# New places in a hand-written schedule: a recurrence that begins inside the end of the pass before, and two input tiles loaded in halves

## What was changed

Four edits, none of which adds or drops a matmul or an element-wise instruction.

1. `PLACES[16]`: the pieces of the recurrence on tile 15 are placed from -1.66 on, that is behind `down(15, 7)` and ahead of `gu(16, 0)`; later pieces of the pass move up too. `hg(4)` goes to the POOL queue in pass 15.
2. `PLACES[15]`: all eight `op(3, .)` and `fin o` come before `down(15, 7)`, and the eight `or(3, .)` before it in the list; `sq f` of tile 16 stays behind it.
3. `PLACES[12]`, `[13]`, `[14]`: other places for most pieces.
4. Tiles 0 and 1 are loaded by 4 DMAs of 1 MB (4 chunks each) instead of 16 of 256 KB; ACT's squares wait for the half. The first weight load waits on POOL for the first half of tile 0, the next four for the second half.

PE's order around the end of pass 15, read off the list. Before: down(15,6), op 0 to 4, down(15,7), op 5 to 7, fin o, fin f(16), gu(16,0), yend(15), gu(16,1) to gu(16,4), fin mx(15), gu(16,5), gu(16,6), lp(15,0). After: down(15,6), op 0 to 7, fin o, down(15,7), yend(15), fin f(16), gu(16,0), gu(16,1), fin mx(15), gu(16,2), gu(16,3), lp(15,0), gu(16,4), gu(16,5), lp(15,1). DVE's order after: or(3, 0 to 7), yr(15, 0 to 2), nr f(16), yr(15, 3 and 4), gu(16,0), yr(15, 5 to 7), gu(16,1), nr mx(15), gu(16,2). ACT's after: down(15,7), sq f 0 to 4, yn(15), sq f 5 to 7, fin f(16).

```diff
     12: {
-        "yr": [2.31, 2.6, 2.6, 6.29, 6.69, 6.88, 7.66, 9.55], "zst": [5.25, 6.61, 7.61, 10.63], "sq mx": [3.9, 4.52,
-        6.47, 7.33, 7.33, 10.11, 10.38, 10.5], "fin mx": [11.7], "nr mx": [12.02, 12.75, 13.99, 14], "hst": [16],
-        "lp": [16.8, 18.07, 18.12, 18.15], "cv": [17.41, 18.16, 19.69, 20.2, 21.75, 21.76, 23.7, 24.03], "xb": [18.4,
...
+        "yr": [-2.4, 2.31, 2.6, 6.29, 6.69, 6.88, 7.66, 8.05], "zst": [4.45, 6.81, 9.21, 10.83], "sq mx": [3.9, 4.55,
+        6.6, 7.51, 7.51, 10.43, 10.72, 10.84], "fin mx": [11.7], "nr mx": [12.02, 12.49, 12.75, 14], "hst": [17.5],
+        "lp": [16.8, 18.07, 18.12, 18.15], "cv": [17.41, 18.16, 19.49, 20, 21.75, 21.76, 23.7, 24.03], "xb": [18.6,
...
     15: {
-        "yr": [-0.89, -0.75, .01, .58, .71, .71, 2.16, 2.16], "zst": [-0.54, -0.49, 10.69, 16.78], "sq mx": [.3, .83,
-        1.18, 1.18, 1.18, 2.08, 2.08, 2.08], "fin mx": [3.9], "nr mx": [3.8, 3.85, 4.18, 4.73], "hst": [4], "lp": [6,
-        7.11, 8.68, 11.38], "cv": [8.6, 8.71, 8.8, 10.81, 11.81, 12.8, 13.31, 15], "xb": [10.2, 11.4, 13.3, 15.9],
-        "lg": [10.4, 12.6, 14, 16.9], "lm": [11.05, 13, 15.09, 18.31], "ix": [10.8, 12.1, 14.14, 18.82], "ls": [11.65,
-        13.78, 15.82, 19.79], "hs": [15.8, 17.8, 21.1, 23.3], "yend": [-1.69], "yn": [-0.89], "hg": [7.7], "q":
-        [10.45, 10.52, 11.07, 11.6], "k": [12.8], "v": [19.35], "hl": [21.1], "sc": [12.9, 13.9, 16.9, 17.9, 18.7, 20,
-        22, 23], "ex": [13.85, 14.22, 17.34, 18.41, 20.99, 21.26, 22.1, 24.18], "nm": [14.76, 15.76, 18.56, 19.56,
-        20.46, 21.76, 24.16, 24.76], "tr": [15.77, 17.94, 21, 21.39, 23.27, 23.56, 24.25, 25.24], "pv": [21.38, 22.88,
-        24.28, 26.28], "gp": [10.51, 19.7, 19.7, 22.6], "yc": [22.1, 22.22, 22.45, 23.35], "sq ln": [22.95, 23.45,
-        23.55, 23.95], "fin ln": [24.45], "nr ln": [25.76, 26.35], "sq la": [26.67, 26.67, 26.67, 26.67], "fin la":
-        [27.07], "nr la": [27.38, 28.68], "zg": [14.2], "op": [28.29, 28.7, 28.78, 28.87, 28.87, 29.3, 29.53, 29.73],
-        "fin o": [29.9], "or": [29.74, 29.74, 29.74, 29.74, 30.69, 30.69, 30.69, 30.69], "sq f": [29.9, 29.9, 30.5,
-        30.5, 30.5, 30.5, 30.5, 30.5], "fin f": [30.7], "nr f": [30.7, 30.9, 30.9, 30.9]},
+        "yr": [-1.29, -1.15, -0.39, .18, .31, 1.76, 1.76, 1.81], "zst": [-8, -3.49, 12.48, 12.49], "sq mx": [.68, .73,
+        1.08, 1.08, 1.8, 1.98, 1.98, 2.08], "fin mx": [3.6], "nr mx": [3.9, 3.95, 4.3, 4.89], "hst": [6.9], "lp":
+        [6.2, 6.91, 8.88, 11.58], "cv": [6.7, 6.81, 8.9, 11.11, 11.91, 12.41, 12.9, 15.1], "xb": [8, 11.2, 13.1,
+        15.7], "lg": [8.7, 11.6, 14, 16.3], "lm": [9.05, 13, 15.09, 18.31], "ix": [7.7, 12, 14.04, 18.52], "ls":
+        [9.65, 13.18, 15.82, 18.79], "hs": [13.9, 16.5, 17.5, 18.8], "yend": [-1.19], "yn": [-1.19], "hg": [7], "q":
+        [10.45, 10.52, 11.07, 11.6], "k": [12.2], "v": [19.15], "hl": [21.8], "sc": [12.9, 13.9, 16.9, 17.5, 18.7, 20,
+        22, 23], "ex": [13.85, 14.62, 17.34, 18.01, 20.66, 20.99, 22.1, 24.18], "nm": [14.96, 15.56, 18.66, 19.66,
+        20.56, 21.16, 24.26, 24.26], "tr": [16.17, 16.35, 21.36, 21.94, 23.24, 23.44, 25.53, 25.53], "pv": [21.58,
+        23.03, 24.38, 26.32], "gp": [10.41, 19.6, 20.5, 22.5], "yc": [22.4, 22.52, 22.75, 23.65], "sq ln": [23.35,
+        23.44, 23.53, 24.32], "fin ln": [25.05], "nr ln": [25.86, 27.35], "sq la": [26.47, 26.67, 26.67, 26.67],
+        "fin la": [27.67], "nr la": [27.38, 28.36], "zg": [15.5], "op": [28.11, 28.15, 28.17, 28.17, 28.29, 28.53,
+        28.53, 28.66], "fin o": [28.96], "or": [28.41, 28.42, 28.43, 28.45, 28.46, 28.96, 28.97, 28.99], "sq f":
+        [29.29, 29.31, 29.33, 29.35, 29.36, 29.52, 29.55, 29.71], "fin f": [30], "nr f": [30.51, 30.52, 30.53, 30.55]},
     16: {
-        "yr": [.11, .21, .41, .9, 1.5, 1.5, 2.3, 2.5], "zst": [2.41, 8.28, 18.6, 21.35], "sq mx": [.4, .45, 1.57,
-        2.74, 2.83, 2.83, 2.84, 3.95], "fin mx": [4.7], "nr mx": [4, 4.29, 4.86, 4.86], "hst": [6.1], "lp": [6.6,
-        8.59, 9.56, 12.37], "cv": [8.11, 8.2, 9.73, 10.14, 11.11, 11.46, 12.61, 13.01], "xb": [8.27, 10.69, 13.5,
-        14.51], "lg": [10.3, 11.5, 14.3, 18.4], "lm": [10.75, 12.25, 15.45, 19.25], "ix": [10.6, 11.93, 15.78, 18.4],
-        "ls": [10.65, 12.35, 16.65, 20.46], "hs": [12.7, 16.19, 20.52, 20.7], "yend": [.02], "yn": [.11], "hg":
-        [4.61], "q": [10.7, 11.26, 12.36, 12.36], "k": [10.9], "v": [14.76], "hl": [6.53], "sc": [12.5, 13.12, 15.75,
-        16.77, 18.4, 19.63, 21.76, 22.18], "ex": [13.35, 14.45, 16.65, 17.65, 19.65, 20.25, 22.65, 22.95], "nm":
-        [14.26, 14.78, 17.69, 19.35, 20.49, 20.92, 23.4, 24.76], "tr": [16.37, 16.64, 18.87, 20.07, 21.97, 22.87,
-        24.17, 24.27], "pv": [17.28, 21.58, 24.08, 25.68], "gp": [20.3, 20.79, 21.08, 21.22], "yc": [21.79, 22.71,
-        23.32, 23.32], "sq ln": [23.48, 23.84, 24.31, 24.35], "fin ln": [26.25], "nr ln": [25.06, 26.15], "sq la":
-        [26.32, 26.39, 27.39, 27.59], "fin la": [28.77], "nr la": [26.81, 28.05], "zg": [27.38], "op": [29.8, 30.3,
-        30.9, 30.9, 30.9, 30.9, 30.9, 30.9], "fin o": [30.9], "or": [28.29, 28.37, 28.94, 29.03, 29.58, 29.58, 29.68,
-        30.63], "sq f": [30.9, 30.9, 30.9, 30.9, 30.9, 30.9, 30.9, 30.9], "fin f": [30.9], "nr f": [30.7, 30.7, 30.7,
-        30.85]},
+        "yr": [-1.44, -1.14, -1.04, -0.44, -0.04, .16, .36, .76], "zst": [-0.64, 6.27, 6.92, 26.66], "sq mx": [.02,
+        .4, .47, .97, 1.15, 1.15, 1.53, 1.63], "fin mx": [1.77], "nr mx": [1.09, 1.51, 1.92, 1.93], "hst": [1.81],
+        "lp": [3.44, 5.84, 6.67, 6.91], "cv": [4.75, 4.84, 6.47, 6.88, 7.8, 8.05, 8.85, 10.25], "xb": [5.31, 7.73,
+        9.84, 11.35], "lg": [6.21, 8.04, 10.14, 13.74], "lm": [7.59, 8.08, 10.29, 14.88], "ix": [7.14, 7.87, 11.22,
+        14.74], "ls": [7.29, 8.72, 11.58, 15.91], "hs": [8.19, 9.16, 12.76, 15.61], "yend": [-1.66], "yn": [-1.55],
+        "hg": [-2.51], "q": [9.49, 10.25, 11.15, 11.25], "k": [11.28], "v": [15.05], "hl": [15.06], "sc": [11.69,
+        12.51, 14.95, 15.97, 17.41, 18.74, 20.87, 21.3], "ex": [13.24, 14.54, 15.84, 17.14, 19.54, 19.54, 21.54,
+        21.74], "nm": [13.45, 14.77, 16.59, 18.55, 19.29, 20.72, 23.5, 23.97], "tr": [16.03, 16.86, 18.36, 20.06,
+        22.26, 22.96, 23.66, 23.86], "pv": [18.27, 20.62, 23.17, 24.9], "gp": [19.78, 19.85, 20.39, 21.02], "yc":
+        [20.63, 21.58, 22.23, 23.5], "sq ln": [21.17, 22.03, 25.01, 25.26], "fin ln": [26.44], "nr ln": [24.92,
+        26.07], "sq la": [25.42, 26.1, 26.1, 26.24], "fin la": [27.37], "nr la": [25.71, 25.98], "zg": [24.3], "op":
+        [29.09, 29.19, 29.19, 29.19, 29.33, 29.39, 30.31, 30.69], "fin o": [30.8], "or": [27.89, 28.5, 28.59, 28.97,
+        29.11, 29.11, 29.29, 30], "sq f": [30.8, 30.8, 30.8, 30.8, 30.8, 30.8, 30.8, 30.8], "fin f": [30.91], "nr f":
+        [30.1, 30.7, 30.7, 30.86]},
...
@@ -779,7 +778,7 @@
                 if kind == "f":
                     src = x_of(t)[:, m, :]
                     if t <= M0:
-                        ac.wait_ge(*S["xld%d%d" % (t % 2, m)][t])
+                        ac.wait_ge(*S["xld%d%d" % (t % 2, m if t > 1 else m // 4 * 4)][t])
                     else:
                         ac.wait_ge(*S["ob"][t - 13, m])
                 elif kind == "mx":
@@ -1287,8 +1286,9 @@
                 po.dma_start(out=z_save[128 * n:128 * (n + 1), cols], in_=xs[13 + n][:, cols]).then_inc(*S["xcp"](n, m))
 
             po.dma_start(out=ident[:], in_=ident_d[:, :]).then_inc(*S["c_idn"]("ident"))
+            po.wait_ge(*S["xld00"][0,])
             cast_load(0)
-            po.wait_ge(*S["xld05"][0,])
+            po.wait_ge(*S["xld04"][0,])
             for u in range(1, NSLOT):
                 cast_load(u)
             po.dma_start(out=wgb[:].rearrange("p a b -> p (a b)"), in_=wg_d[:, :]).then_inc(*S["c_wg"]("wgb"))
@@ -1370,6 +1370,10 @@
                     sp.wait_ge(*S["zst%d%d" % (t % 2, m // 2)][t - 2])
                 sp.dma_start(out=x_of(t)[:, m, :], in_=xs[t][:, NT * m:NT * (m + 1)]).then_inc(*S["xld%d%d" % (t % 2, m)](t))
 
+            def xload_half(t, m):
+                sp.dma_start(out=X[t][:, m:m + 4, :].rearrange("p a b -> p (a b)"),
+                             in_=xs[t][:, NT * m:NT * (m + 4)]).then_inc(*S["xld%d%d" % (t, m)](t))
+
             def zst(t, q):
 
                 sp.wait_ge(*S["yb"][t, 2 * q + 1])
@@ -1398,10 +1402,9 @@
             sp.dma_start(out=vec[:], in_=vecs_d[:, :]).then_inc(*S["c_vec"]("vec"))
             does = {"gu": gu, "down": down, "lp": lp, "gp": gp, "q": q, "k": k_, "v": v, "op": op, "xload": xload,
                     "zst": zst, "hst": hst, "hs": hs}
-            for p in order[:8]:
-                xload(*p[1:])
-            for m in range(8):
-                xload(1, m)
+            for t in range(2):
+                for m in (0, 4):
+                    xload_half(t, m)
             sp.dma_start(out=table[:], in_=table_d[:, :]).then_inc(*S["c_tab"]("table"))
```

9 lines of the change are left out of this document (3 added, 6 removed), and 54 rows, old and new, of the table PLACES.

## The program it belongs to

```python
for l in range(DEPTH):
    x = x + 0.5 * rms_norm(swiglu(rms_norm(x, ffn1_pre_g), ffn1_w_gu, ffn1_w_down), ffn1_post_g)
    y = hybrid_mixer(rms_norm(x, mix_pre_g), w_in, ...)
    x = x + rms_norm(y, mix_post_g)
    x = x + 0.5 * rms_norm(swiglu(rms_norm(x, ffn2_pre_g), ffn2_w_gu, ffn2_w_down), ffn2_post_g)
```

## Baseline

| what | us |
|---|---|
| median of 3 runs | 2686.65 |
| fastest, slowest of 3 | 2684.96, 3070.58 |
| the profiled execution's own time | 2684.93 |
| its span on the slowest core (core 1) | 2683.4 |
| spans of the other cores | 2662.9 to 2678.6 |
| PE busy in that span | 2562.7 (96%) |
| DVE, ACT busy | 1544.6, 1449.2 |
| mean granted clock, by core | 0.982 to 0.985 |

### Its profile

How to read it: one execution, slowest core, us unless ns; L and a number is a source line. 1 busy time by engine, 2 the same in 40 slices (tenths; PEclk the granted TensorE clock), 3 DMA queues, 4 the chain that set the end, 5 groups by cost and what they waited for, 6 DMA issues and landing times.

```text
span 2683.4 us, 41741 instructions; the slowest of 8 cores (2662.9 to 2683.4 us)
## 1 busy us (share of the span) xinstructions
PE 2562.7 (96%) x12120; PEld 1152.6 (43%) x12120; DVE 1544.6 (58%) x2468; ACT 1449.2 (54%) x2425; POOL 216.1 (8%) x262
## 2 busy tenths in 40 slices
PE   6999999999999999999999999999999999799797
PEld 2444444444444444444444444444444344244343
DVE  3330776465646465655555766766855666477352
ACT  3122585546463637373646585776764657457421
POOL 1110000000000000000000000012222212000000
PEclk9999999999999999999999999999999999899898
DMA  9976567676868676767877665556466665356344
GB/s 203 171 148 140 146 157 194 175 190 169 203 165 212 166 215 165 213 184 228 204 220 201 200 189 187 177 163 192 159 195 198 191 189 182 110 186 195 98 151 132
DMA packets 178971, 480.50 MB, mean 179 GB/s; under 512 B 27904, under 2 KB 36224, under 8 KB 175808
## 3 DMA queue, kind: packets, MB, share of 16 engines
q1 hardware_dynamic: 136800, 356.67, 43.1%
q0 software_dynamic: 41952, 121.16, 21.8%
HBM read 454.72 MB, written 93.06 MB: 204 GB/s over the span
## 4 chain that ended last, share of the span: by engine, by line
PE 82%; DMA 6%; DVE 5%; issue 3%; ACT 3%; SPq 0%; DVEq 0%; ACTq 0%; POOL 0%; POOLq 0%
PE ps L573 23%; PE ps L579 23%; PE ps L603 22%; PE ps L559 8%; PE ps L619 2%; DMA s_ring<-bd 2%; PE ps L591 1%; DMA s_X<-xs 1%; DMA s_ring<-bwin 1%; PE ps L634 1%; PE ps L692 1%; DVE s_hnf L1020 1%; PE ps L682 1%; DVE s_y L980 0%; DVE s_ycat L1128 0%
## 5 line engine op out<-in xcount | busy, mean ns | idle before, releaser
L573 PE MATMUL ps<-s_hnf,s_ring 128*128 128x512 bf16 x3168 | 766.3, 384 | 19.8 <-DVE s_hnf L1020 10.7
L579 PE MATMUL ps<-s_hnf,s_ring 128*128 128x512 bf16 x3168 | 755.2, 382 | 0.0
L603 PE MATMUL ps<-s_act,s_ring 128*128 128x512 bf16 x2992 | 669.7, 380 | 8.3 <-DMA s_ring<-bd 7.3
L741 ACT ACTIVATE s_sg<-ps 128x512 f32<-128x512 f32 x396 | 235.4, 595 | 513.2 <-PE ps L573 502.7
L966 DVE SCALAR_TENSOR_TENSOR s_sg<-s_sg,ps 128x512 f32<-128x512 f32 x396 | 271.2, 685 | 409.9 <-ACT s_sg L741 401.3
L573 PEld LDWEIGHTS ps<-s_hnf,s_ring 128*128 128x128 bf16 x3168 | 308.0, 98 | 406.4 <-issue 56.4
L579 PEld LDWEIGHTS ps<-s_hnf,s_ring 128*128 128x128 bf16 x3168 | 311.9, 98 | 378.9 <-issue 10.5
L603 PEld LDWEIGHTS ps<-s_act,s_ring 128*128 128x128 bf16 x2992 | 291.5, 98 | 364.1 <-issue 20.3
L972 DVE TENSOR_TENSOR s_act<-ps,s_sg 128x512 bf16<-128x512 f32 x374 | 258.8, 692 | 74.9 <-PE ps L579 49.3
L559 PE MATMUL ps<-s_hnm,s_ring 128*128 128x512 bf16 x832 | 194.9, 380 | 8.9 <-DVE s_hnm L1020 4.9
L795 ACT ACTIVATE s_sqn<-s_X 128x512 bf16<-128x512 f32 x256 | 156.4, 625 | 78.7 <-DVE s_X L983 49.8
(11 more groups left out here) (163 smaller groups left out, 2198.1 us busy)
## 6 DMA issues: line engine op xcount, KB each, us to landing
s_ring<-bgu SPq DMA_DIRECT2D x286, 512.0 KB
s_ring<-bd SPq DMA_DIRECT2D x208, 352.0 KB
s_ring<-bwin SPq DMA_DIRECT2D x114, 256.0 KB
s_X<-xs SPq DMA_DIRECT2D x96, 256.0 KB, 4.4
z_save<-s_X SPq DMA_DIRECT2D x32, 512.0 KB, 6.0
s_ring<-wgu POOLq DMA_DIRECT2D x22, 512.0 KB
bgu<-s_ring SPq DMA_DIRECT2D x22, 512.0 KB, 8.4
bgu<-wgu POOLq DMA_DIRECT2D x22, 512.0 KB, 9.1
```

The lines of the kernel that those rows point to most:

```text
L573: ins = pe.matmul(bg[:], lhsT=w[:, kk * 256:kk * 256 + 128], rhs=hnf[s % 2][:, kk, :], start=(kk == 0), stop=(kk == 7))
L579: ins = pe.matmul(bu[:], lhsT=w[:, kk * 256 + 128:kk * 256 + 256], rhs=hnf[s % 2][:, kk, :], start=(kk == 0), stop=(kk == 7))
L603: ins = pe.matmul(bank[:], lhsT=w[:, kk % HJ * 128:(kk % HJ + 1) * 128], rhs=act_of(s, kk), start=(kk == 0), stop=(kk == NJ - 1))
L741: ac.activation(out=sg[n % 2][:], in_=ps[2 * (n % 2)][:], func=AF.Tanh, scale=0.5).then_inc(*S["sig"](s, j))
```

## A guess before measuring

PE was taken as busy nearly without a break in passes 3 to 14, the rest many small waits around passes 15 and 16; 5.0 + 0 + 6.0 + 3.7 + 2.0 + 1.0 = 17.7 us off 2684.9 gave 2667 us, range 2653 to 2688.

## Timing with the edit

The kernel now needs 0.87% less time.

The changed kernel takes 0.9913 of the time of the kernel before, 95% interval 0.9897 to 0.9928, which is 23 us less and within 2%. The runs compared took 2657.7, 2660.3, 2661.2 and 2663.9 us; the profiled one is that of 2661.2. (Some runs of both kernels have one die at a lower clock and take up to 3095 us; all comparisons here leave those out.)

A forecast was written before the change was run, and what follows sets the result against it.

The forecast's parts named there:

- the likeliest one: The forecast case for the whole kernel: 2657 to 2675 us, chance 0.55.
- rival A: Front of pass 16: weights behind hst(15) take 12.5 us and 30 matmuls run at the lower clock; 2678 us, chance 0.18.
- rival C: Pass 16: PE stays at 1.2 GHz from fin mx to gu(16,6), about 100 matmuls; slower, 2693 us, chance 0.09.
- rival B: End of pass 15: yn(15) late behind down(15,7)'s readout, yr(15,0) blocks nr f, border gives 1 us; 2674 us, chance 0.13.
- Border: Passes 15 to 16: down(15,7) behind fin o fills PE's wait, gu(16,1) comes earlier; 5.0 us gained, bounds 2 and 6.1.
- Front of pass 16: From fin mx(15) to lp(15,1): waits and slow clock cost 7.3 us before and after; no gain, bounds 3 better, 6 worse.
- Rest of pass 16: The stall for the last gather goes, smaller waits go, k(4) costs 3.6 us; 6.0 us gained, bounds 2 and 9.6.
- Pass 15: tr(3,0) no longer waits, earlier zst stores free POOL's weight loads, yr(14) spread out; 3.7 us gained, bounds 0 and 5.
- Passes 12 to 14: The 1.76 us wait for lp(11,2)'s weights goes, lg(12,1)'s 5.0 us stays; 2.0 us gained, bounds -4 and +6.
- the mark that I had set: Sign that the prediction is wrong: a new wait of over 3 us in passes 12 to 14.
- Start: Tiles 0 and 1: earlier tiles, weights at 23.3 us, no 0.6 us wait for tile 1; 1.0 us gained, bounds -2.5 and 2.8.
- Clock: PE's granted clock, 0.63 at the border and 0.93 in pass 16 before; below 0.93 in pass 16 would show the prediction wrong.

The follow-up runs named there:

- yr_behind: The changed kernel with yr(15,0) to (15,3) behind nr f(16) instead of three of them ahead of it; 0.9916 of the time of the kernel before.
- late_h: The changed kernel with the last state store, its gather hl(4), yc(4) and sq ln(4) back at late places; 0.9902 of the time of the kernel before.
- start_only: The kernel before with only tiles 0 and 1 in 1 MB loads and first weights behind the first half; 0.9997 of the time of the kernel before.
- start_now: The changed kernel without the first weight load's wait for the first half of tile 0; 0.9891 of the time of the kernel before.

## Review

### Why the prediction was right, and where it was not

The time was 2661.2 us for the profiled run where 2667 was forecast: 23.7 us gained, and 17.7 forecast. The case was the likeliest one: neither the waits of rival A nor the held clock of rival C came, and rival B's yn(15) was not late. Most steps were right in kind, and several had the wrong size:

- **Border, 5.0: right.** 4.7 us on the slowest cores, 5.6 on the median, and 6.5 without the yr. Each link stands in the rows: fin o 13.8 us behind op(3,0), down(15,7) behind it, three yr, nr f. Its weights were not late. The yr were to cost 1.1 us (6.1 without them, 5.0 with them and yend(15) moved) and cost 0.9.
- **Front of pass 16, 0: the step that failed, mis-sized.** The forecast had 7.3 us of loss on both sides, before and after. After, PE waits 1.07 at fin mx (2.7 forecast) and 1.95 at lp(15,0) (1.6 forecast); the 1 us for lp(15,1)'s weights does not show, nor do the 2 us of clock, as every eight matmuls from 2331.99 on take 1.89 us. 3.4 us were gained, 0.4 beyond the bound of 3. yr_behind shows what it hangs on: with the yr late it would have been 4.6 us worse, near the other bound of 6.
- **Rest of pass 16, 6.0: right in kind, mis-sized.** The gather is no longer waited for. But the 5.7 us were read on core 1, and on core 3, with a wait as long, down(16,3) took 5.35 us and not 7.28: gu(16,21) to op(4,0) took 60.1 us on core 1 and 54.5 on the median. The median core gained 2.6, the slowest 9.2. The new loss at k(4) was put at 3.6; sc(4,0) waits 0.9 for it and another sc 1.0. late_h shows that the place of the store and of yc is worth 1.6 us on the median and 4.0 at most.
- **Pass 15, 3.7: 2.6, and 0.5 on the slowest cores.** (Its sum as written gives 4.0, and with the waits that it names, 2.2 + 2.3 - 3.6, it is 3.8.) PE's idle time fell by about 1 us only, from 10.6 to 11.6 us before to 10.1 to 10.3 on five cores; the rest is clock, and cores 2 and 3 took 166.5 and 166.9 us already before, as long as these five now. tr(3,0) has no wait, as forecast, but tr(3,1) waits 1.7 us, and lg(14,3) 2.6 us for xcb; the slowest core has 2.0 us for gate weights at gu(15,13) besides. The step that failed is that a freed wait was written down whole, with nothing for what is late next.
- **Passes 12 to 14, 2.0: 3.5.** The wait for lp(11,2) went and took lg(11,1)'s 1.5 us along. That the 5.0 us at lg(12,1) keep their neighbours was wrong as written, and nearly right in effect: 2.5 to 4.0 us at tr(2,7) and 0.3 to 0.7 at lg(12,1) replace them. By the mark that I had set, a new wait of over 3 us, this step missed on core 1.
- **Start, 1.0: 1.6 us at gu(1,0) on the slowest cores and 2.5 on the median, and nothing that the time of start_only shows.** Here too the slowest core misled: tile 1's last chunk kept ACT waiting 0.6 us on core 1, but 4.3 on core 4 and 3.5 on core 5, so gu(1,0) began anywhere from 37.7 to 43.3 us, and now from 36.9 to 37.9. (Four other kernels with the old start have medians of 36.8 to 41.0, so a size of 2.5 is rough.) The weights landed at 23.04, where 23.3 was taken. In 16:22 the queues moved 224 and 231 packets, one for one. The mean of 4.2 KB for a packet of the tile's queue (0.94 MB / 224) is that of 8 KB packets of the tile and of very small ones; the tile's own packets are four times the size of the 2 KB of the weights, as forecast. The Trainium skill, DMA: Bandwidth & Descriptors, section on queues, rings and completion order, has each engine drain a packet of one queue before it turns to the next; by that rule the forecast had put the weights at 22.7 and the start's gain at 2.3 us. The trace agrees with the alternation in that the counts are equal; a landing at 23.04 lies between the two figures, and the gain is too uneven over the cores to choose by. What I did not ask is whether the wait was needed at all: start_now says no, and it costs 2.0 us.
- **Clock.** It rose in both stretches, 0.63 to 0.71 and 0.93 to 0.96. On the border it fell all the same: gu(16,0) has 5.2 us for its first 8 matmuls.

That the sum came out near was partly luck: front and rest together were forecast at 6.0 and gave 6.0 on the median, the front 3.4 more than forecast and the rest 3.4 less. And the 23.8 us of the metric have some 6 us in them by which the slowest core gained more than the median. Most of them are the late gather: the slowest core before lost 6.5 us in gu(16,21) to op(4,0) against the fastest, and no core of the changed kernel loses any there.

The prediction began with the statement that PE is busy nearly without a break in passes 3 to 14. On the slowest core it overlooked 7.3 us of waits for down weights in passes 2 to 10, more than any one term of its sum; the change does not touch them, and they are still there.

Open: why the down weights come late on some cores and not on others between gu(2,0) and gu(11,0), and which core it meets. It is in every kernel here, on other cores each time, and it is as large as most of the effects.

### What to carry to other kernels

Read a stall on several cores before you price it: here the slowest core's was 6.5 us and the median core's 1, and the metric follows whichever core is hit. Where the end of one piece gates the next, keep a block of independent matmuls for the place behind the last sum, and count what else must come early for it (here the weights of the ops, which came 1.9 to 3.9 us late when the ops were moved ahead of two downs). When a new order removes a wait, look one piece further for what is late next, and where a change adds a wait, try it without.

### What the runs showed of the hardware

- The first casting load of weights, issued at 9.93 us behind tile 0's first half, landed 13.1 us later. Issued at 2.29 us, beside the tile's own loads (1.51 us on), it made the tile's second half about 0.8 us later (squared from 13.9 us on in the median of eight cores, instead of 13.1), and gu(0,0) 2.6 us earlier.
- Tile loads in 8 KB packets share the engines with the weights' 2 KB packets nearly one for one in number (224 and 231 in 6 us), but half of the 224 were packets of under 512 bytes: a mean of 4.2 KB hides both sizes.
- A stretch of the schedule without a DMA wait repeats to 0.1 us over the six cores, both dies and three chips (gu(16,7) to (16,14): 37.5 to 37.6 us in nine kernels). A difference of 1 us in such a stretch is seen from one profile, while the times need about 3 us.
- The same store and gather, in the same place of the schedule, kept DVE waiting from 1.1 to 10.3 us over 40 cores (five kernels), and the same down weights came up to 3.4 us late on some cores and in time on others.
